# Four products at the head of the gate, second branch and up stages issued in two column pieces

**Profile.** How to read it: one execution, slowest core, us unless ns; L and a number is a source line. 1 busy time by engine, 2 the same in 40 slices (tenths; PEclk the granted TensorE clock), 3 DMA queues, 4 the chain that set the end, 5 groups by cost and what they waited for, 6 DMA issues and landing times. The chain is left out here.

```text
span 2588.2 us, 46256 instructions
## 1 busy us (share of the span) xinstructions
PE 2481.5 (96%) x17358; PEld 2202.6 (85%) x17358; DVE 1627.2 (63%) x2462; ACT 1336.0 (52%) x2167; POOL 589.3 (23%) x429
## 2 busy tenths in 40 slices
PE   6999999999899998999999999998999999989998
PEld 5886899888599988876899899887998899769986
DVE  3665877567477757774777566556665655566455
ACT  3444566454547645545477454445554554455544
POOL 1110333221032321101233233020230332112311
PEclk8999999999999999999999999999999999989999
DMA  8576556566245555474455666562456466524663
GB/s 279 176 230 202 164 170 186 168 188 205 72 141 172 185 168 160 150 235 156 155 181 185 188 207 195 168 203 90 143 184 203 147 199 191 169 85 150 189 200 121
DMA packets 332947, 450.30 MB, mean 174 GB/s; under 512 B 28192, under 2 KB 207392, under 8 KB 332768
## 3 DMA queue, kind: packets, MB, share of 16 engines
q1 hardware_dynamic: 332400, 446.32, 54.8%
q0 software_dynamic: 368, 1.57, 0.2%
HBM read 446.73 MB, written 1.05 MB: 173 GB/s over the span
## 5 line engine op out<-in xcount | busy, mean ns | idle before, releaser
L751 DVE TENSOR_TENSOR wlo<-raw,whi 128x1024 fp32r<-128x1024 f32 (+4 forms) x631 | 812.7, 1301 | 631.8 <-ACT whi L745 626.8
L745 ACT CAST whi<-raw 128x1024 fp32r<-128x1024 f32 (+2 forms) x776 | 767.9, 1006 | 653.9 <-PE S L1049 232.9
L1065 PE MATMUL S<-hhi,whi 128*128 128x256 f32 x1952 | 547.4, 280 | 3.5 <-DVE wlo L751 1.9
L1065 PE MATMUL S<-hlo,whi 128*128 128x256 f32 x1952 | 544.4, 279 | 1.2 <-DVE hlo L2015 1.1
L1065 PE MATMUL S<-hhi,wlo 128*128 128x256 f32 x1952 | 544.6, 279 | 0.0
L751 POOL TENSOR_TENSOR wlo<-raw,whi 128x1024 fp32r<-128x1024 f32 (+3 forms) x145 | 341.1, 2352 | 697.0 <-ACT whi L745 695.9
L1065 PEld LDWEIGHTS S<-hhi,whi 128*128 128x128 f32 x1952 | 366.4, 188 | 5.1 <-issue 3.4
L1065 PEld LDWEIGHTS S<-hlo,whi 128*128 128x128 f32 x1952 | 366.1, 188 | 1.8 <-DVE hlo L2015 1.7
L1065 PEld LDWEIGHTS S<-hhi,wlo 128*128 128x128 f32 x1952 | 366.8, 188 | 0.0
L1065 PE MATMUL G<-hhi,whi 128*128 128x256 f32 x1088 | 305.7, 281 | 0.7 <-ACT hhi L1423 0.4
L1065 PE MATMUL G<-hlo,whi 128*128 128x256 f32 x1088 | 302.3, 280 | 0.1
(11 more groups left out here) (375 smaller groups left out, 4368.5 us busy)
## 6 DMA issues: line engine op xcount, KB each, us to landing
raw<-in_ffn_wi SPq DMA_DIRECT2D x352, 256.0 KB, 3.6
raw<-in_w_up SPq DMA_DIRECT2D x264, 256.0 KB, 3.6
modw<-in_w_mod SPq DMA_DIRECT2D x192, 256.0 KB, 4.8
raw<-in_w_in SPq DMA_DIRECT2D x192, 256.0 KB, 3.0
raw<-in_ffn_wo SPq DMA_DIRECT2D x160, 256.0 KB, 3.5
raw<-in_w_down SPq DMA_DIRECT2D x120, 256.0 KB, 3.3
raw<-in_a_wqkv SPq DMA_DIRECT2D x72, 256.0 KB, 3.1
raw<-in_w_o SPq DMA_DIRECT2D x48, 256.0 KB, 3.2
```

The source lines that it names most:

```text
L745: act.copy(whi[:, n0 % SPLIT, z, w], raw[:, n0 % RAW, z, w]).then_inc(hi_done, 1)
L751: eng.tensor_tensor(wlo[:, n0 % SPLIT, z, w], raw[:, n0 % RAW, z, w], whi[:, n0 % SPLIT, z, w].bitcast(F32), ALU.subtract)\
L1065: mm = pe.matmul(out_[:, m * T:(m + 1) * T], w, x, start=first and c == 0 and m == 0 and z == 0, stop=last and c == kc - 1 and z == len(te ...
```

**Starting point.**

| what | before |
|---|---|
| median of 3 runs | 2585.04 us (2583.99 to 2592.39) |
| profiled execution | 2589.98 us, span 2588.2 us |
| TensorE matmul busy | 2481.5 us (96%), 17358 instructions |
| TensorE weight load busy | 2202.6 us (85%), 17358 instructions |
| VectorE busy | 1627.2 us (63%) |
| ScalarE busy | 1336.0 us (52%) |
| GpSimd busy | 589.3 us (23%) |
| mean granted TensorE clock | 0.986 |
| DMA | 450.30 MB, mean 174 GB/s |

**Computes.**

```python
# first block, per layer
proj = h @ lp["w_in"]                    # its last 3 * 1024 columns are the gates
y = (g_mla * (o_mla.reshape(b, l, MLA_HEADS * MLA_V) @ lp["w_br_mla"])
     + g_gqa * (o_gqa.reshape(b, l, GQA_HEADS * GQA_DIM) @ lp["w_br_gqa"])
     + g_four * (o_four @ lp["w_four"]))
u = h @ lp["w_up"]                       # then a convolution of width 3 over the tokens
# second block, twice per layer
gate, up = jnp.split(x @ wi, 2, axis=-1)
return (jax.nn.silu(gate) * up) @ wo
```

**Change tried.** In the first slot of a gate stage, of a second branch stage (its first unit) and of an up stage (its second unit), four of the 24 products are issued as two matmuls each, over columns 0 to 95 and 96 to 255, with the same weights. They are products 3, 7 and 11 for the first PSUM bank, and 4 for the second. The up stages with a convolution now have their first loop turn unrolled too, on every engine, so that the second unit has a number of its own.

```diff
+PIECE, IN_PIECES = 96, (3, 7, 11, 16)
...
-                gemm("up", NF // 2, KD, l=l, w=("w_up", l), conv=True)
+                gemm("up", NF // 2, KD, l=l, s=s, w=("w_up", l), conv=True)
...
-        if st.n == 0 or st.kind == "up" and not st.conv or by_residue(st):
+        if st.n == 0 or st.kind == "up" or by_residue(st):
...
+        def in_pieces(st, k, h, b):
+
+            if h or not isinstance(k, int):
+                return ()
+            first = {"gates": 0, "br": 0 if st.part else None, "up": 1}.get(st.kind)
+            return [n - 12 * b for n in IN_PIECES] if k == first else ()
...
-                                mm = pe.matmul(out_[:, m * T:(m + 1) * T], w, x, start=first and c == 0 and m == 0 and z == 0,
+                                o = out_[:, m * T:(m + 1) * T]
+                                if (m * kc + c) * 3 + z in pieces:
+                                    for cols_ in (slice(0, PIECE), slice(PIECE, T)):
+                                        mm = pe.matmul(o[:, cols_], w, x[:, cols_], start=False, stop=False, skip_group_check=True)
+                                    continue
+                                mm = pe.matmul(o, w, x, start=first and c == 0 and m == 0 and z == 0,
                                                stop=last and c == kc - 1 and z == len(terms) - 1, skip_group_check=True)
```

More of the change, by code:

```diff
@@ L1035, in product, with passes @@
                     merged = before(st, "br")
-                def passes(b, j, r, kc, c0, n, first, last, fresh):
+                def passes(b, j, r, kc, c0, n, first, last, fresh, pieces):
                     out_ = acc(st, j, b)
@@ L1091, in unit @@
                         c0 = sum(shapes[:h]) + (4 * ((k + branch) // 2) if st.kind == "br" else 0)
-                        passes(b, j, r, kc, c0, n, h == 0, h == per - 1, fresh).then_inc(bank_done[b], 1)
+                        passes(b, j, r, kc, c0, n, h == 0, h == per - 1, fresh, in_pieces(st, k, h, b)).then_inc(bank_done[b], 1)
                         if b and st.kind == "down" and inner(st) and k == 1 and h in (5, 6, 7, 8):
```

**Forecast.** The prediction took TensorE, busy for 96% of the span, as the bound. Saving 39 to 48 us on closer spacing, less 2 to 7 us for the pieces, gave 2548 us, with a range of 2505 to 2601.

**After the run.** Run time went down by 1.1%.

| what | before | after |
|---|---|---|
| median of 4 runs each | 2585.72 us (2583.99 to 2592.39) | 2558.50 us (2555.95 to 2560.28) |
| profiled execution | 2589.98 us, span 2588.2 us | 2557.91 us, span 2555.8 us |
| TensorE matmul busy | 2481.5 us, 17358 instructions | 2447.9 us, 17422 instructions |
| VectorE, ScalarE busy | 1627.2 and 1336.0 us | 1621.6 and 1317.4 us |
| mean granted TensorE clock | 0.986 | 0.989 |

The kernel became faster: the ratio is 0.9891, with a 95% interval of 0.9874 to 0.9908, which is 24 to 33 us of 2585.72. It does the same work with 64 more matmuls, and TensorE is still busy for 96% of the span.

A forecast was written before the change was run, and what follows sets the result against it.

The forecast's parts named there:

- TensorE sets the time, so its spacing is what counts: Whole kernel: TensorE is busy for 96% of the span; in an up stage each product takes about 116 ns.
- The spacing is not fixed by the shape, and a short piece early in a dense run shifts it: Dense runs: they keep the spacing they fell into; a short early piece may shift it, saving 4 to 5 ns per product.
- 9,700 products follow the pieces and gain 39 to 48 us: Products behind the pieces: about 9,700, each saving 4 to 5 ns, together 39 to 48 us.
- The pieces cost 2 to 7 us: 16 stages, 64 more weight loads and matmuls: 2 to 7 us, between under 1 us and 7.4 us by price per piece.
- The gates hide a little of the cost: Gate stages: waits on VectorE that follow them, 4.6 us in three, can hide a little of the pieces' cost.
- The way to the slower side, a piece under 256 columns that streams several times slower per column: Split products: spacing stays, 300 ns more per pair, 19 us, about 2602 us; slower by over 0.3% had chance 0.29.

**Why the prediction was right.**

The main cause: TensorE has two spacings for the same product of 256 columns at the full clock, 117.8 ns and 113.3 ns from start to start, and keeps the one it is in until something disturbs it. Four split products at the head moved it from the long to the short one in each of the 16 stages. In the traces the short steps rose from 49 of 9,856 to 8417 of 9,734, worth 37.2 us, against 6.7 us for the 64 split products, which leaves 30.5 us; the median fell by 27.2 us, from 2585.72 to 2558.50 us. With the same split products at the end of the stages the kernel took 2589.51 us beside 2585.29 us of the kernel before: the cost without the gain.

Point by point:

- *TensorE sets the time, so its spacing is what counts.* Right. It stayed busy for 96% of the span. The 16 stages with split products became 32.0 us shorter in the profiled executions, and shorter waits account for only 1.5 us of that; a 20 us window in an up stage is busy for 20.00 of 20 us before and after. The 116 ns per product that the prediction took from the count of a window were a little low: a window counts products that lie partly in it, and the starts give 117.8 ns.
- *The spacing is not fixed by the shape, and a short piece early in a dense run shifts it.* Right, and the step that carried the forecast. The piece need not be short: with the four products split 128 and 128 columns, and not 96 and 160, the kernel took 2558.73 us. The evidence for this step was thin: 512-column products at 0.233 and 0.227 us in two kinds of stage. The 4 to 5 ns per product estimated from that difference of 6.5 ns met the measured 4.45 ns, but nothing measured ties the one number to the other; that the size fitted has to be called luck. The range, 2505 to 2601 us, held a large gain, no change and a loss, so that the measured time lies in it says little; what bears the forecast out is the count of steps.
- *9,700 products follow the pieces and gain 39 to 48 us.* Too much, and the first reason why the forecast of 2548 us lies 10 us below the measured time. The count was wrong: in the trace after, 8,960 products follow the first split product of their stage, since the first unit of each up stage and the whole first branch stages stand ahead. 8368 steps gained, 37.2 us. In one up stage a wait of 0.47 us on VectorE brought the long spacing back for the last 376 steps, and in one gate stage the last 44 were long again.
- *The pieces cost 2 to 7 us.* The upper end was right: 6.7 us, the second reason. One split product costs about what one more weight load does: a split product and the one behind it, three loads, took 340 ns instead of 236, and 128 and 128 columns cost the same as 96 and 160. The weight loads of these products start no less than 108 ns apart in the traces of both kernels and of the three other runs. The Trainium skill, "TensorE: Matmul & The Clock Gate", section "LDWEIGHTS (loading the stationary operand)", gives about P / 1.2 ns for a load of P columns, which makes an estimate of 106.7 ns for 128. The 108 ns between starts agree with that; the load records themselves are 0.19 us long and overlap.
- *The gates hide a little of the cost.* Not seen: the wait on VectorE behind the gates was 4.6 us in three cases before and 4.8 us in three after.
- *The way to the slower side, a piece under 256 columns that streams several times slower per column.* It did not occur. Behind a piece of 96 columns the next matmul started 44 ns later, and a split cost 0.105 us and not 0.3. The sum for this way had a slip: 64 x 0.3 us = 19 us on top of 2585 us make 2604 us, and not 2602, and either lies above the range that was given.

Two other causes were open before the runs. The unrolled first turn of the convolving up stages is ruled out, since it was kept when the split products went to the end of the stages, and nothing was gained. The granted clock is ruled out as well: it was 0.986 in the profiled execution before and 0.989 after, but 0.991 with the split products at the end (span 2587.8 us) and 0.987 with products split 128 and 128 (span 2556.6 us).

What inside the engine holds the two spacings apart was not found. One split product was not enough: with the first of the four alone the kernel took 2585.49 us, and in its profiled execution, the slowest of ten, only one gate stage of the 16 stages went over for good. In the changed kernel every stage was at 113.3 ns behind the third split product. Four were not always enough either: split 128 and 128, they left one up stage of 16 at the long spacing.

**What to carry to other kernels.**

Where TensorE is busy all the time and waits for nothing, compare the starts of equal products, in ns, between stages and with the columns at the granted clock: a steady excess of a few ns in thousands of products can be a spacing it fell into and not its limit. Try a few split products at the head of each long dense run, and count their price: each cost 0.105 us here, one alone mostly did nothing, and a pause later in the run can undo them. A control with the same disturbance at the end of the run shows whether the gain comes from what stands behind it.

**What the runs showed of the hardware that was not expected.**

The two spacings are steady to a nanosecond: 256 columns at 2.4 GHz are 106.7 ns, and the steps were 113.3 or 117.8 ns on average, with next to nothing between in runs of over 900 products. The Trainium skill, "TensorE: Matmul & The Clock Gate", section "Back-to-back issue gap", gives columns divided by 2.4 plus 2.5 ns for an isolated matmul at the full clock, an estimate of 109.2 ns for 256 columns, and says that in a stream of weight loads and matmuls both together set the spacing. It has no figure for such a stream at 256 columns; the two spacings measured here lie 4.1 and 8.6 ns above the isolated one.

The short spacing also came without any split product. The kernel before fell into it once for more than two steps, in an up stage of the second block; the timeline of its weight loads, and then of its matmuls:

```profile
1837.60 0.19 PEld L1065 LDWEIGHTS G<-hhi,wlo 128*128 128x128 f32 x1
1837.73 0.19 PEld L1065 LDWEIGHTS G<-hlo,whi 128*128 128x128 f32 x1
...
1837.95 0.19 PEld L1065 LDWEIGHTS G<-hhi,wlo 128*128 128x128 f32 x1
1838.12 0.19 PEld L1065 LDWEIGHTS G<-hlo,whi 128*128 128x128 f32 x1
```

```profile
1838.35 0.28 PE L1065 MATMUL G<-hhi,whi 128*128 128x256 f32 x1
1838.46 0.28 PE L1065 MATMUL G<-hlo,whi 128*128 128x256 f32 x1
1838.57 0.28 PE L1065 MATMUL G<-hhi,wlo 128*128 128x256 f32 x1
1838.68 0.28 PE L1065 MATMUL G<-hhi,whi 128*128 128x256 f32 x1
```

Two weight loads came late, 0.13 and 0.17 us after the one before them instead of 0.12, and the products behind them started 0.11 us apart for some 5 us, until two products of another kind stood between. A late weight load does not always do this: in the next but one up stage of the same trace two loads were late by as much, and the steps behind them stayed at 0.12 us.

```profile
2364.79 0.19 PEld L1065 LDWEIGHTS G<-hhi,wlo 128*128 128x128 f32 x1
2364.92 0.19 PEld L1065 LDWEIGHTS G<-hlo,whi 128*128 128x128 f32 x1
...
2365.14 0.19 PEld L1065 LDWEIGHTS G<-hhi,wlo 128*128 128x128 f32 x1
2365.31 0.19 PEld L1065 LDWEIGHTS G<-hlo,whi 128*128 128x128 f32 x1
```

```profile
2365.53 0.28 PE L1065 MATMUL G<-hhi,whi 128*128 128x256 f32 x1
2365.65 0.28 PE L1065 MATMUL G<-hlo,whi 128*128 128x256 f32 x1
2365.77 0.28 PE L1065 MATMUL G<-hhi,wlo 128*128 128x256 f32 x1
```

So a late weight load may shift the spacing, as one split product may, and what decides it stays open. No run delayed a load on purpose.
